# Entry of attention reordered on VectorE and ScalarE, and the values product in alternating PSUM banks

## The diff under test

VectorE takes the maxima of units 2 and 3 and the norms of steps 10 and 11 ahead of the low parts of steps 8 to 10 at the entry of attention; the low part of the weights of step 12 moves ahead of the norm of step 9, and that of step 13 one unit later. ScalarE takes the exponent of unit 2 ahead of its attention loop, and the root of step 11, its high part and the high part of the weights of step 13 one unit later. The product with the values goes to bank 7 or, for the heads 5, 7, 9, 11, 13 and 15, to bank 3, 5 or 4, and `values(g)` waits for the sum of the last head in the same bank instead of the head before it.

```diff
--- before.py
+++ after.py
@@ -379,7 +379,11 @@
         def turned_bank(n):
             return turn_bank(n)[:, 0:CHUNKS * ROWS].rearrange("p (c q) -> p c q", q=ROWS)
 
-        O_BANK, AUX = 7, 5
+        AUX = 5
+
+        def o_bank(g):
+
+            return {5: 3, 7: 3, 9: 3, 11: 3, 13: 5, 15: 4}.get(g, 7)
 
         def spread_bank(group, half):
 
@@ -655,6 +659,7 @@
                 step_root(s_ - 1)
                 exponent(n)
                 step_high(s_ - 1)
+            exponent(2)
 
             def probs_high(n):
 
@@ -677,7 +682,7 @@
                 if g == 4:
 
                     act.wait_ge(w_used, len(V_PANELS) + len(PROJ))
-                act.activation(mix_of(g // 2)[own_half(h), :], one(O_BANK)[HD:P, 0:NQ], ACT.Copy).then_inc(o_half, 1)
+                act.activation(mix_of(g // 2)[own_half(h), :], one(o_bank(g))[HD:P, 0:NQ], ACT.Copy).then_inc(o_half, 1)
 
             def group_square(group, half):
                 act.wait_ge(norm_dve, 5 * group + 3 + half)
@@ -702,15 +707,15 @@
             for n in range(UNITS + 4):
                 if n >= 5 and n % 2 == 1:
                     out_half((n - 5) // 2)
-                if 1 < n < UNITS:
+                if 2 < n < UNITS:
                     exponent(n)
-                if n == 0:
-                    step_root(LAST_Q)
                 if n and n - 1 < UNITS:
                     probs_high(n - 1)
                 if n == 1:
+                    step_root(LAST_Q)
+                if n == 2:
                     step_high(LAST_Q)
-                if n == 2:
+                if n == 3:
                     weight_hi(INDEX["vb", 0])
                 if n == 4:
                     step_square(KB_STEP)
@@ -938,13 +943,18 @@
                     step_low(s_ - 1)
             step_mean(LAST_Q - 2)
             highest(0)
+            weight_lo(INDEX["kb", 0])
             step_norm(LAST_Q - 2)
-            weight_lo(INDEX["kb", 0])
-            step_low(LAST_Q - 3)
             step_mean(LAST_Q - 1)
             highest(1)
+            step_norm(LAST_Q - 1)
+            highest(2)
+            step_low(LAST_Q - 3)
+            step_mean(LAST_Q)
             step_low(LAST_Q - 2)
-            step_norm(LAST_Q - 1)
+            step_norm(LAST_Q)
+            highest(3)
+            step_low(LAST_Q - 1)
 
             def vb_low(t):
 
@@ -962,7 +972,7 @@
             def out_sum(g):
                 dve.wait_ge(o_half, g + 1)
                 dst = mix_of(g // 2)[own_half(g % HEADS), :]
-                dve.tensor_tensor(dst, one(O_BANK)[0:HD, 0:NQ], dst, ALU.add).then_inc(o_out, 1)
+                dve.tensor_tensor(dst, one(o_bank(g))[0:HD, 0:NQ], dst, ALU.add).then_inc(o_out, 1)
 
             def group_inverse(group):
                 dve.wait_ge(expd, PER_GROUP * (group + 1))
@@ -995,20 +1005,15 @@
                 dve.tensor_tensor(mixl[:, c, :], mix_of(c), f32(mixh[:, c, :]), ALU.subtract).then_inc(mix_lo, 1)
 
             for n in range(UNITS + 4):
-                if 1 < n < UNITS:
+                if 3 < n < UNITS:
                     highest(n)
-                if n == 0:
-                    step_mean(LAST_Q)
-                    step_norm(LAST_Q)
-                if n == 1:
-                    step_low(LAST_Q - 1)
                 if n >= 5 and n % 2 == 1:
                     out_sum((n - 5) // 2)
                 if n >= 2 and n - 2 < UNITS:
                     probs_low(n - 2)
                 if n == 2:
                     step_low(LAST_Q)
-                if n == 3:
+                if n == 4:
                     weight_lo(INDEX["vb", 0])
                 if n == 6:
                     step_mean(KB_STEP)
@@ -1280,9 +1285,11 @@
                 group, h = divmod(g, HEADS)
                 hi, lo = pt_h[group][g % 3], pt_l[group][g % 3]
                 pe.wait_ge(p_lo, 2 * g + 2)
-                if g:
-                    pe.wait_ge(o_out, g)
-                o = one(O_BANK)
+
+                last = max((i for i in range(g) if o_bank(i) == o_bank(g)), default=None)
+                if last is not None:
+                    pe.wait_ge(o_out, last + 1)
+                o = one(o_bank(g))
                 if g == 0:
 
                     pe.wait_ge(mean_eps, LAST_Q + 1)
```

## What the kernel has to compute

```python
def _layer(x, t5_table, norm1_g, w_in, qn_a_g, kn_a_g, rpb_a, qn_b_g, kn_b_g, sink_b,
           outn_a_g, outn_b_g, w_out, norm2_g, w_gate, w_up, w_down):
    h = _rmsnorm(x, norm1_g)
    qa, ka, va, qb, kb, vb = jnp.split(h @ w_in, SPLITS, axis=-1)
    qa = _rmsnorm(qa.reshape(B, L, NA_HEADS, HEAD_DIM), qn_a_g)
    ka = _rmsnorm(ka.reshape(B, L, NA_HEADS, HEAD_DIM), kn_a_g)
    qb = _rmsnorm(qb.reshape(B, L, WG_HEADS, HEAD_DIM), qn_b_g)
    kb = _rmsnorm(kb.reshape(B, L, WG_KV_HEADS, HEAD_DIM), kn_b_g)
    ...
    oa = _neighbourhood_attn(qa, ka, va, rpb_a)      # softmax(q k + bias) v over a 2-D window
    ob = _windowed_gqa(qb, kb, vb, t5_table, sink_b) # the same over a band of +-128, with a sink
    mix = jnp.concatenate([_rmsnorm(oa, outn_a_g), _rmsnorm(ob, outn_b_g)], axis=-1)
    x = x + mix @ w_out
    h = _rmsnorm(x, norm2_g)
    return x + (jax.nn.silu(h @ w_gate) * (h @ w_up)) @ w_down
```

## Baseline

| | |
|---|---|
| time, median of 3 runs | 361.28 us (360.84 to 361.74) |
| time of the profiled execution | 360.0 us |
| its span, slowest core (all cores) | 358.2 us (355.3 to 358.2 us) |
| granted TensorE clock, mean of a core | 0.981 to 0.990 |
| TensorE matmul busy | 337.2 us (94%) |
| VectorE busy | 257.5 us (72%) |
| ScalarE busy | 226.8 us (63%) |
| DMA | 60.75 MB, mean 170 GB/s |

### One profiled run, no edit

The page is one execution under the profiler, slowest core; times in us unless marked ns, Lnnn a source line. Parts: engine busy times, 40 slices in busy tenths (PEclk is TensorE's granted clock), DMA queues, the critical chain, the costliest instruction groups (busy, mean ns, idle before and its releaser), DMA issues.

```text
span 358.2 us, 5908 instructions; the slowest of 8 cores (355.3 to 358.2 us)
## 1 busy us (share of the span) xinstructions
PE 337.2 (94%) x2182; PEld 311.9 (87%) x2182; DVE 257.5 (72%) x476; ACT 226.8 (63%) x429; POOL 12.8 (4%) x12
## 2 busy tenths in 40 slices
PE   8799999999699987998999899999999999999995
PEld 6587778888598865877999899999999999999995
DVE  2794468977847766787387798888888888757652
ACT  3982767677648778797368676666666665545430
POOL 3000000000000202201000000000000000000000
PEclk9999999999879996999999999999999999999999
DMA  7984149431324053603745488666667666576600
GB/s 183 315 306 123 59 155 279 156 133 59 123 80 132 1 159 113 189 4 89 265 136 219 132 280 268 207 225 231 202 219 226 212 214 232 185 250 211 179 12 24
DMA packets 21260, 60.75 MB, mean 170 GB/s; under 512 B 2400, under 2 KB 4960, under 8 KB 21232
## 3 DMA queue, kind: packets, MB, share of 16 engines
q1 hardware_dynamic: 21232, 60.38, 53.0%
HBM read 59.52 MB, written 0.85 MB: 169 GB/s over the span
## 4 chain that ended last, share of the span: by engine, by line
PE 73%; DVE 11%; ACT 10%; issue 3%; DMA 2%; SPq 0%; ACTq 0%; DVEq 0%
PE bank L1421 30%; PE bank L1422 14%; PE bank L343 6%; PE bank L345 6%; PE bank L344 6%; DVE w_lo L879 3%; PE bank L1259 3%; ACT w_hi L536 2%; PE bank L1274 2%; DMA x_raw<-x_win 2%; DVE ka L865 1%; PE bank L1330 1%; DVE probs L924 1%; ACT root L575 1%; ACT probs L604 1%
## 5 line engine op out<-in xcount | busy, mean ns | idle before, releaser
L879 DVE TENSOR_TENSOR w_lo<-w_raw,w_hi 128x1024 fp32r<-128x1024 f32 (+1 forms) x88 | 106.9, 1218 | 29.9 <-ACT w_hi L536 29.2
L536 ACT ACTIVATE w_hi<-w_raw 128x1024 fp32r<-128x1024 f32 (+1 forms) x92 | 96.2, 1047 | 22.8 <-PE bank L1422 21.0
L1421 PE MATMUL bank<-x_hl,w_hi 128*128 128x416 f32 x352 | 106.8, 369 | 1.2 <-DVE w_lo L879 1.2
L1422 PE MATMUL bank<-x_hl,w_lo 128*128 128x208 f32 x352 | 91.2, 259 | 0.0
L1421 PEld LDWEIGHTS bank<-x_hl,w_hi 128*128 128x128 f32 x352 | 66.3, 188 | 2.1 <-DVE w_lo L879 1.5
L1422 PEld LDWEIGHTS bank<-x_hl,w_lo 128*128 128x128 f32 x352 | 67.4, 191 | 0.0
L1421 PE MATMUL bank<-hidden_hl,w_hi 128*128 128x416 f32 x176 | 53.3, 368 | 0.0
L1422 PE MATMUL bank<-hidden_hl,w_lo 128*128 128x208 f32 x176 | 45.6, 259 | 0.0
L343 PE MATMUL bank<-xh,w_hi 128*128 128x208 f32 (+3 forms) x128 | 43.3, 338 | 1.6 <-DVE w_lo L879 1.6
L345 PE MATMUL bank<-xh,w_lo 128*128 128x208 f32 (+3 forms) x128 | 40.9, 319 | 0.0
L344 PE MATMUL bank<-xl,w_hi 128*128 128x208 f32 (+3 forms) x128 | 40.7, 318 | 0.0
(11 more groups left out here) (137 smaller groups left out, 538.2 us busy)
## 6 DMA issues: line engine op xcount, KB each, us to landing
w_raw<-panels SPq DMA_DIRECT2D x91, 512.0 KB, 4.6
bias<-table_a SPq DMA_DIRECT2D x16, 208.0 KB
bias<-table_b SPq DMA_DIRECT2D x16, 208.0 KB
x_raw<-x_win SPq DMA_DIRECT2D x7, 408.0 KB, 10.2
x_res<-x_win SPq DMA_DIRECT2D x1, 832.0 KB, 7.2
y_out<-y_sb SPq DMA_DIRECT2D x8, 104.0 KB, 2.8
w_raw<-panels SPq DMA_DIRECT2D x2, 256.0 KB, 3.8
x_raw<-x_win SPq DMA_DIRECT2D x1, 256.0 KB, 4.6
```

The lines of the kernel that those rows point to most:

```text
L536: act.activation(hi_lo(p)[0][:, cols], raw(p)[:, cols], ACT.Copy).then_inc(w_hi_done, 1)
L879: dve.tensor_tensor(lo[:, cols], raw(p)[:, cols], f32(hi[:, cols]), ALU.subtract).then_inc(w_lo_dve, 1)
L1421: pe.matmul(out, w[0], hl.rearrange("p a q -> p (a q)"), start=start, stop=False, skip_group_check=True)
L1422: return pe.matmul(out[:, 0:NQ], w[1], hl[:, 0, :], start=False, stop=stop, skip_group_check=True)
```

## Expected

TensorE was taken as the path: 3.4 + 0.4 us of waits and 2.6 us of slow matmuls removed (6.4 us), some 1.5 us of new wait back, net 4.9 us. Forecast 356.4 us, 8 in 10 between 354.4 and 359.4 us.

## Measured

The kernel now needs 1.2% less time.

The changed kernel takes 357.07 us (median of 4 runs, 355.07 to 358.05) against 361.06 us of the kernel before beside it: ratio 0.988, 95% interval 0.9834 to 0.9926, 4.0 us faster. The profiled execution took 355.07 us; its slowest core is core 4, as before, with a span of 353.3 us against 358.2 us.

The account below looks back on a forecast made before the run.

Parts of the forecast that it names:

- The waits removed: Entry of attention: TensorE's waits for the maximum of unit 2 and step 12's low part of the weights vanish, 3.4 + 0.4 us.
- The new wait: Before the transposes of unit 2: TensorE waits some 1.5 us for the low part of the first probabilities.
- The slow matmuls: Behind the 3.44 us gap: about 5.2 us of matmuls at half rate would take 2.6 us, saving 2.6 us.
- The two banks: Products with the values, both kinds of attention: no idle time before them, so two banks for O bring nothing.
- The stages behind shift together: Stages behind the entry of attention wait on each other and shift together; no separate size given.
- The way to the other side: Idle time moves to unit 2, clock falls there, later low parts delay units 3 to 5: 362.6 us; slower: 0.07.

## Afterwards

### Why the prediction came out right, with one term too large

**Main cause.** The kernel is 4.0 us faster (357.07 against 361.06 us) because VectorE takes the maxima and norms at the entry of attention ahead of low parts that nobody needs yet. TensorE no longer stands idle for 3.44 us before the scores of the fifth unit (unit 4, counted from 0), and its clock no longer falls to half behind the gap. With the new order alone and one bank for the product with the values the kernel took 356.03 us against 360.2 us (ratio 0.9875), with the bank change alone 360.26 us against 360.2 us (1.0006). The order of ScalarE was changed together with that of VectorE, and its share was not measured.

**The waits removed, forecast as 3.4 + 0.4 us: right, and somewhat too small.** Both are gone in the trace. The maximum of unit 2 was forecast near 90.5 us; it started at 91.22 us on a core whose first scores came 1.35 us later than in the trace before (84.77 against 83.42 us), so at 89.9 us on the old count, and ended 0.7 us later. From start to start of TensorE's instructions, the wait for that maximum was worth 3.67 us. The part ahead of it became 0.94 us shorter, where 0.4 us was forecast; part of this is that TensorE had also waited for the maximum of unit 1, 0.34 us on the weight load of those scores, which the idle time of its matmuls doesn't show.

The prediction read the late maximum as standing behind two norms and three low parts. Behind the maximum of unit 1 stood two norms and two low parts; the third low part, of step 8, stood ahead of the maximum of unit 1 already. And 1.36 us of the delay was VectorE itself standing idle before the norm of step 11, until ScalarE had its root.

**The new wait, forecast as 1.5 us: right.** TensorE waits 1.63 to 1.69 us before the transposes of unit 2 for the low part of the first probabilities. VectorE's work between the first scores and the transposes of unit 5 is 16.83 us in both kernels; that low part now stands behind the low parts of steps 8, 9 and 10, a norm and the maximum of unit 3.

**The slow matmuls, forecast as 2.6 us: too large.** The size was read from the profiled slowest core, where half rate lasted longer than on the other seven: from 97.0 to about 102.7 us, against 96.7 to 100.0 us on core 5. On the slowest core that is 5.7 us of matmuls, where the prediction read 5.2 us. With the gap filled by dummy matmuls, so that the wait stays and the clock stays up, the stretch from the first scores to the transposes of unit 5 took 22.2 us on all cores, against 23.77 us on a typical core (1.5 us) and 24.84 us on the slowest (2.6 us), and the kernel gained 1.5 us as a whole. With the clock at that price the forecast's sum is 3.4 + 0.4 + 1.5 - 1.5 = 3.8 us. The stretch itself became 4.31 us shorter (23.77 to 19.46 us): from start to start, 3.67 + 0.94 us of waits removed and 1.5 us of clock, less 1.8 us for the new wait (4.44 us from the scores of unit 4 to the transposes of unit 2, against 2.62 us with the gap filled). So the clock was sized too high and the waits too low, and part of the forecast's closeness is that the two misses offset each other.

The glossary of the Trainium skill (TensorE: Matmul & The Clock Gate, Terms) puts the penalty at the throttled time times the share of the clock that is missing. As an estimate from it, a mean clock of 0.93 over 23.77 us makes 1.7 us, near the 1.5 us measured. On core 5 TensorE was busy in 3.00 of the 3.00 us from 97 to 100 us, at a granted clock of 0.50, so the difference isn't idle time, and its cause stays open.

**The two banks, forecast as nothing: right.** The products with the values never had idle time before them, and the bank change alone left the time as it was (ratio 1.0006). The sum that they waited for stands in VectorE's queue ahead of the low part that the transposes of the same unit wait for, so the wait of the transposes, which come first on TensorE, covered that of the product.

**The stages behind shift together: right.** From the transposes of unit 5 to the scores behind the wait of 2.1 us at the change of kinds of attention it takes 28.92 to 28.98 us in the cores of the kernel before, the changed one and the reordered one with one bank. What varies is the stretch behind that wait: up to the transposes that wait 0.65 us for ScalarE's exponent it takes 25.5 to 26.5 us before and 25.5 to 26.8 us after, with a second fall of the clock that stands in both kernels (mean clock 0.72 from 134 to 140 us on core 4 after). It spreads the cores by about a microsecond, as does the clock in the opening 40 us: two cores of the changed kernel had a mean clock of 0.86 from 20 to 40 us, and their first scores came at 84.8 us, against 83.1 to 83.7 us on the others. The changed kernel's runs lie 3.0 us apart.

**The way to the other side did not happen.** The prediction priced it at 362.6 us; it needed the clock to fall behind the new wait and units 3 to 5 to be held up. The new wait is one gap of 1.6 to 1.7 us, and the granted clock stayed at 1.00 behind it on all eight cores. From the transposes of unit 2 to those of unit 5 it took 6.06 us before (core 5) and 6.08 us after (core 2). The danger was real: with only one maximum moved, two waits of 1.40 and 1.33 us, the second starting 0.55 us after the first had ended, were followed by a fall of the clock on four of eight cores, at 1.5 us.

### What to carry to other kernels

Where one engine feeds several consumers from one in-order queue, put first what the busiest engine asks for next, even if no work is saved: here the same 16.83 us of VectorE work in another order, with ScalarE's order to match, gave 4 us. Ask of each wait whether another wait of the same engine already covers it before paying banks for it. Price a clock fall from all cores, not from the slowest of one execution: here the slowest was the one on which it lasted longest, 2.6 us against 1.5 us. Read waits from the starts of instructions and from the weight loads too, not from the idle time of matmuls alone.

### What the runs showed of the hardware

- The same program with the same waits had its clock fall on four cores and not on the other four: 23.23 to 23.28 us against 21.70 to 21.74 us for one stretch, with two gaps of 1.40 and 1.33 us close together. A single gap of 1.63 to 1.69 us never took it down on 16 cores of two traces; one of 3.42 to 3.46 us did on all 16 cores of two others. The Trainium skill (TensorE: Matmul & The Clock Gate, Part 1: The HAM clock gate) says that the half clock is the default and that recent activity of the array releases it. The filled gap agrees: with dummy matmuls in it the granted clock stayed at 1.00 (2.4 GHz) on all eight cores.
- One trace, that of the filled gap, showed a further fall of the clock on one core, to a mean of 0.57 from 172 to 176 us, with TensorE busy in all of the 6 us from 170 to 176 us. The stretch around it, from the transposes behind the wait for ScalarE's exponent to the products behind the next wait of 1.2 us, took 41.99 us there and 40.62 to 40.66 us on the other cores of all kernels. Its cause stays open.
